# First stage of a streaming encoder layer: transposed input, ten projection units per chunk, squares on GpSimd

**Trace summary.** How to read it: one execution, slowest core, us unless ns; L and a number is a source line. 1 busy time by engine, 2 the same in 40 slices (tenths; PEclk the granted TensorE clock), 3 DMA queues, 4 the chain that set the end, 5 groups by cost and what they waited for, 6 DMA issues and landing times.

```text
span 741.3 us, 12247 instructions; the slowest of 8 cores (730.9 to 741.3 us)
## 1 busy us (share of the span) xinstructions
PE 666.0 (90%) x3868; PEld 349.8 (47%) x3868; DVE 296.9 (40%) x466; ACT 337.9 (46%) x596; POOL 171.3 (23%) x233
## 2 busy tenths in 40 slices
PE   4778787999999999986777999999986999999998
PEld 2444444555555555542322444444443555555554
DVE  2465543330003355445778344544642211221243
ACT  4376744883333333356776775767531111111100
POOL 3000001000007867230010123222310332233310
PEclk9999978999999999998999999999998999999999
DMA  8968847112120213130012343544587455443373
GB/s 202 243 185 100 118 113 118 30 29 43 30 43 15 41 18 58 15 57 1 1 22 75 58 72 57 73 73 71 87 191 206 97 122 136 105 104 57 58 184 149
DMA packets 36270, 64.08 MB, mean 86 GB/s; under 512 B 3665, under 2 KB 18193, under 8 KB 36210
## 3 DMA queue, kind: packets, MB, share of 16 engines
q0 software_dynamic: 17552, 31.27, 27.6%
q1 hardware_dynamic: 18656, 32.05, 16.1%
q10 hardware_dynamic: 2, 0.00, 0.0%
HBM read 82.39 MB, written 12.64 MB: 128 GB/s over the span
## 4 chain that ended last, share of the span: by engine, by line
PE 66%; ACT 10%; issue 8%; DMA 7%; POOL 4%; DVE 4%; ACTq 0%; SPq 0%; DVEq 0%; POOLq 0%
PE psum L965 56%; DMA ring<-wts 3%; ACT ga L699 2%; PE psum L1044 2%; ACT arena L729 2%; PE psum L1070 2%; PE psum L1074 2%; PE psum L1021 2%; ACT ga L674 2%; DMA yT<-xrx 1%; ACT ga L701 1%; PE psum L1060 1%; DMA yT<-pw_sb 1%; POOL arena L634 1%; POOL arena L638 1%
## 5 line engine op out<-in xcount | busy, mean ns | idle before, releaser
L965 PE MATMUL psum<-hT,ring 128*128 128x416 bf16 x2000 | 382.3, 346 | 13.4 <-DVE hT L810 5.0
L965 PEld LDWEIGHTS psum<-hT,ring 128*128 128x128 bf16 x2000 | 195.0, 99 | 178.8 <-issue 35.8
L585 POOL DMA_DIRECT2D ring<-wts x116 | 63.3, 548 | 321.1 <-PE psum L965 308.4
L729 ACT ACTIVATE arena<-psum 128x1024 bf16<-128x1024 f32 (+1 forms) x70 | 65.2, 932 | 27.9 <-PE psum L1044 25.6
L788 ACT ACTIVATE arena<-psum 128x416 bf16<-128x416 f32 x48 | 24.8, 517 | 111.7 <-PE psum L965 111.6
L933 DVE SCALAR_TENSOR_TENSOR arena<-arena,psum 128x416 f32<-128x416 bf16 x48 | 28.2, 588 | 105.1 <-PE psum L965 105.1
L863 DVE TENSOR_TENSOR arena<-arena 128x1024 bf16<-128x1024 bf16 (+1 forms) x70 | 46.3, 666 | 53.3 <-ACT arena L729 38.9
L965 PE MATMUL psum<-ga,ring 128*128 128x416 bf16 x320 | 64.3, 345 | 0.0
L965 PE MATMUL psum<-gp,ring 128*128 128x416 bf16 x320 | 63.0, 340 | 0.0
L965 PE MATMUL psum<-qm,ring 128*128 128x416 bf16 x320 | 58.1, 339 | 4.3 <-DVE xrx L947 1.9
L891 DVE TENSOR_TENSOR arena<-arena 128x860 f32<-128x860 f32 (+1 forms) x20 | 21.4, 1072 | 74.0 <-ACT arena L753 67.4
(11 more groups left out here) (84 smaller groups left out, 632.8 us busy)
## 6 DMA issues: line engine op xcount, KB each, us to landing
ring<-wts POOLq DMA_DIRECT2D x116, 256.0 KB, 4.7
gp<-x SPq DMA_DIRECT2D x16, 512.0 KB, 14.1
yT<-arena SPq DMA_DIRECT2D x28, 208.0 KB, 1.9
arena<-xT SPq DMA_DIRECT2D x6, 832.0 KB, 4.3
scr<-ga SPq DMA_DIRECT2D x1, 3072.0 KB, 33.6
arena<-scr SPq DMA_DIRECT2D x4, 512.0 KB, 7.8
pw_sb<-xT SPq DMA_DIRECT2D x6, 208.0 KB, 4.5
xrx<-xT SPq DMA_DIRECT2D x6, 208.0 KB, 4.4
```

The lines of the kernel that those rows point to most:

```text
L585: e.dma_start(out=ring[:, i % RING, :], in_=wts[STORED.index((typ, j))]).then_inc(w_in[i % RING], 16)
L729: e.activation(out=praw[0:nk, n % 2, :, 0:4 * nq], in_=pb01[0:nk, :, 0:4 * nq], func=AF.Exp, scale=0.125).then_inc(sc_gone, 1)
L965: ins = e.matmul(pb[b][:, 0:CH], lhsT=wb[:, kc, :], rhs=src[:, kc, cols(c)], start=(kc == 0), stop=(kc == 7))
```

**Starting point.**

| what | value |
|---|---|
| median of 3 runs | 742.37 us (738.9 to 742.82) |
| the profiled execution, its own time | 742.84 us |
| span of the profiled (slowest) core | 741.3 us, cores 730.9 to 741.3 |
| busy over the span: TensorE / ScalarE / VectorE / GpSimd | 666.0 / 337.9 / 296.9 / 171.3 us |
| TensorE busy in 0 to 25 us / 25 to 50 / 50 to 75 / 75 to 100 | 10.98 / 20.69 / 19.01 / 20.51 us |
| TensorE busy in 100 to 125 us / 125 to 150 / 165 to 200 | 18.06 / 25.00 / 35.00 us |
| mean granted TensorE clock in 100 to 125 us | 0.82 |
| first projection matmul of the first stage starts at | 27.98 us |
| a tile of x (512 KB) from issue to landing, median | 14.1 us |
| bytes moved in the first 45 us or so | 200 to 290 GB/s for most of it |

**Reference program.**

```python
def rmsnorm(x, gain):
    xf = x.astype(jnp.float32)
    y = xf * lax.rsqrt(jnp.mean(xf * xf, axis=-1, keepdims=True) + EPS)
    return (y * gain.astype(jnp.float32)).astype(x.dtype)

def branch_inputs(x, norm_gain, w_in, q_gain, k_gain):
    h = rmsnorm(x, norm_gain)                      # D_MODEL = 1024
    z = h @ w_in
    q, k, v, ag, pu, pg, ma, mp = jnp.split(z, pts, axis=-1)
    q = rmsnorm(q.reshape(B, N, N_HEADS, HEAD_DIM), q_gain)      # 16 heads of 64
    k = rmsnorm(k.reshape(B, N, N_KV_HEADS, HEAD_DIM), k_gain)   # 4 heads of 64
    v = v.reshape(B, N, N_KV_HEADS, HEAD_DIM)
    return q, k, v, ag, pu, pg, ma, mp
```

**Patch.** x is now read in the transposed layout that the last stage already used for the residual, one chunk of 1024 features by 416 tokens at a time. The mean square of a token, a sum over partitions, is a float32 matmul with a matrix of 1/1024; for chunk 0 ScalarE makes the squares and eight matmuls sum them, and for chunks 1 to 4 GpSimd makes the squares and adds the eight blocks to one in four tensor operations, and one matmul sums it. ScalarE makes Ln and Exp of the 128x416 result, and VectorE writes `hT` in eight operations per chunk; TensorE's transposes are gone. All ten units of a chunk (k0, k1, q0 to q7) run together, and head norms are done for two units at a time: two block matmuls into banks 5 and 6, one Ln and one Exp over both. k and v weights have buffers of their own outside the ring.

```diff
-    for c in range(NCH):
-        for n, (typ, i) in enumerate([("k", 0), ("k", 1), ("q", 0), ("q", 1), ("q", 2), ("q", 3)]):
-            unit(typ, i, c)
...
-    for i in range(4, 8):
-        for c in range(NCH):
-            unit("q", i, c)
+SQUARES = ((1, 0, 0, 1), (1, 1, 0, 2), (2, 0, 1, 1), (2, 1, 1, 2), (3, 0, 1, 8), (3, 1, 1, 9), (4, 0, 2, 4), (4, 1, 2, 5))
+MEANS = ((0, 6), (1, 6), (2, 1), (3, 0))
+    for p in range(4):
+        step("sq", 0, p)
+    mean(0)
+    norms(0, range(8))
     for c in range(NCH):
+        for n, (typ, i) in enumerate([("k", 0), ("k", 1)] + [("q", i) for i in range(8)]):
             unit(typ, i, c)
+            for cs, p, cw, nw in SQUARES:
+                if (cw, nw) == (c, n):
+                    step("sq", cs, p)
+                    if p == 1:
+                        step("tree", cs)
+            if (c, n) in MEANS:
+                mean(c + 1)
+            n0 = 4
+            if 0 <= n - n0 < len(TILES[c]):
+                values(TILES[c][n - n0])
+            if (c, n) in NORMS:
+                norms(c + 1, NORMS[c, n])
...
     def unit(typ, i, c):
         step("qa", typ, i, c, banks=[bk.rot(0, 5)], blocks=[(typ, i, 0)])
-        flush()
         waiting.append((typ, i, c))
+        if len(waiting) == 3:
+            step("qb", waiting.pop(0), waiting.pop(0))
...
 GpSimd
-            for i in range(4):
+            load_fixed(0)
+            e.wait_ge(x0_in[2], 16)
+            load_fixed(1)
+            for i in range(3):
                 load(i)
+            load_fixed(2)
+            load_fixed(3)
+            for i in range(3, RING):
+                load(i)
...
+                elif kind == "sq" and a[0] > 0:
+                    e.wait_ge(*full(("ms", c - 1)))
+                    e.wait_ge(x_in[2 * (c % 3) + p], 16 * (2 if c == 4 else 1))
+                    e.tensor_tensor(out=sqf[:, ks, :], in0=xbuf[c % 3][:, ks, :], in1=xbuf[c % 3][:, ks, :], op=ALU.mult).then_inc(xsq_done, 1)
+                elif kind == "tree":
+                    e.tensor_tensor(out=sqf[:, 0:2, :], in0=sqf[:, 0:2, :], in1=sqf[:, 2:4, :], op=ALU.add).then_inc(tree, 1)
+                    e.tensor_tensor(out=sqf[:, 4:6, :], in0=sqf[:, 4:6, :], in1=sqf[:, 6:8, :], op=ALU.add).then_inc(tree, 1)
+                    e.tensor_tensor(out=sqf[:, 0:2, :], in0=sqf[:, 0:2, :], in1=sqf[:, 4:6, :], op=ALU.add).then_inc(tree, 1)
+                    e.tensor_tensor(out=sqf[:, 0, :], in0=sqf[:, 0, :], in1=sqf[:, 1, :], op=ALU.add).then_inc(tree, 1)
...
 ScalarE
+                    if c == 0:
+                        e.activation(out=sqf[:, ks, :], in_=xbuf[0][:, ks, :], func=AF.Square).then_inc(xsq_done, 1)
+                    e.activation(out=rsx[:, c % 2, :], in_=pb[b][:, 0:CH], func=AF.Ln, bias=EPS).then_inc(emptied[b], 1)
+                    e.activation(out=rsx[:, c % 2, :], in_=rsx[:, c % 2, :], func=AF.Exp, scale=-0.5).then_inc(rx_done, 1)
...
+                    e.activation(out=rst[:, n % 2, :, :], in_=pb56[:, :, 0:CH], func=AF.Ln, bias=EPS).then_inc(mean_gone, 1)
+                    e.activation(out=rst[:, n % 2, :, :], in_=rst[:, n % 2, :, :], func=AF.Exp, scale=-0.5).then_inc(rs_done, 1)
...
 VectorE
+                    e.scalar_tensor_tensor(out=hT[:, k, cols(c)], in0=xbuf[c % 3][:, k, :], scalar=gain8[:, k:k + 1], in1=rsx[:, c % 2, :], op0=ALU.mult, op1=ALU.mult).then_inc(h_done, 1)
```

More of the change, by code:

```diff
@@ L21 @@
 RING = 8
-XS = 8
 GORDER = (3, 2, 1, 0)
@@ L34 @@
 NBLK = len(STORED)
+SQUARES = ((1, 0, 0, 1), (1, 1, 0, 2), (2, 0, 1, 1), (2, 1, 1, 2), (3, 0, 1, 8), (3, 1, 1, 9), (4, 0, 2, 4), (4, 1, 2, 5))
+MEANS = ((0, 6), (1, 6), (2, 1), (3, 0))
+NORMS = {(c, n): range(2 * (n - 6), 2 * (n - 5)) for c in range(2) for n in range(6, 10)}
+NORMS.update({(c, n): range(n - 4 + c, n - 3 + c) for c in range(2, 4) for n in range(4 - c, 12 - c)})
+STATIC = (("k", 0, 0), ("k", 1, 0), ("v", 0, 0), ("v", 1, 0))
 def cols(c):
@@ L89, in values, with mean, norms @@
     def values(t):
         for sq in range(1 if t < NT else 2):
[L91 to L100, removed]
+            step("v", t, sq, banks=[bk.use(7)], blocks=[("v", 0, 0), ("v", 1, 0)])
+    def mean(c):
+        step("ms", c, banks=[bk.use(7)])
+    def norms(c, ks):
+        for k in ks:
+            step("ht", c, k)
@@ L364, in build_program @@
         gaf = ga[:, :, :].rearrange("p b n -> p (b n)").bitcast(F32)
[L365 to L379, removed]
+        xbuf = [gpf[:, 8 * CH * i:8 * CH * (i + 1)].rearrange("p (k c) -> p k c", k=8) for i in range(2)]
+        xbuf.append(arena[:, AT:AT + 8 * CH].rearrange("p (k c) -> p k c", k=8))
+        fixed = arena[:, AT + 8 * CH:AT + 8 * CH + 2048].bitcast(BF16).rearrange("p (i c) -> p i c", i=4)
+        rst = gpf[:, 16 * CH:20 * CH].rearrange("p (i w c) -> p i w c", i=2, w=2)
+        sqf = gaf[:, 0:3328].rearrange("p (k c) -> p k c", k=8)
+        sqr = gaf[:, 3328:4160].bitcast(BF16).rearrange("p (i c) -> p i c", i=4)
+        rsx = gaf[:, 4160:4992].rearrange("p (i c) -> p i c", i=2)
+        kf = gaf[:, 4992:5312].rearrange("p (b c) -> p b c", b=2)
+        vo = gaf[:, 5312:6080].rearrange("p (i c) -> p i c", i=3)
+        S_sb = gaf[0:16, 6080:6464]
+        G_sb = gaf[0:32, 6464:6848]
+        tb = gaf[0:32, 6848:6864]
+        ones_f = gaf[:, 6864:6992]
+        esink = gaf[:, 6992:7072].rearrange("p (i c) -> p i c", i=5)
+        eparts = gaf[:, 7072:7088].bitcast(BF16).rearrange("p (i c) -> p i c", i=2)
         psum = es.enter_context(nc.psum_tensor("psum", [128, 8 * 512], F32))
@@ L388, in build_program @@
         w_in = [sem("w_in%d" % i) for i in range(RING)]
-        x_in = [sem("x_in%d" % i) for i in range(XS)]
+        x0_in = [sem("x0_in%d" % i) for i in range(4)]
+        x_in = [sem("x_in%d" % i) for i in range(6)]
+        fixed_in = [sem("fixed_in%d" % i) for i in range(4)]
         xr_in = [sem("xr_in%d" % i) for i in range(6)]
@@ L402, in build_program @@
         ones_done = sem("ones_done")
-        gain_done = sem("gain_done")
         esink_done = sem("esink_done")
-        stat = sem("stat")
-        hp_done = sem("hp_done")
+        xsq_done = sem("xsq_done")
+        tree = sem("tree")
+        rx_done = sem("rx_done")
+        h_done = sem("h_done")
+        mean_full = sem("mean_full")
+        mean_gone = sem("mean_gone")
         sq_done = sem("sq_done")
@@ L454, in build_program @@
             for blk in blocks:
+                if blk in STATIC:
+                    continue
                 if blk not in final_step:
@@ L461, in build_program @@
             loads_at.setdefault(final_step[order[i - RING]] + 1, []).append(i)
-        units = [a for kind, a, banks, blocks in steps if kind == "qb"]
+        units = [u for kind, a, banks, blocks in steps if kind == "qb" for u in a]
         items = [a for kind, a, banks, blocks in steps if kind == "pv"]
@@ L496, in key_tile, with x_load @@
             return kT[h, kb, SEQ + 16 * sq:SEQ + 16 * sq + 16], vv[0:16, NT + sq, g], 16
[L498 to L502, removed]
+        def x_load(e, c):
+            for p in range(2):
+                e.dma_start(out=xbuf[c % 3][:, 4 * p:4 * p + 4, :].rearrange("p k c -> p (k c)"), in_=xT[2 * c + p]).then_inc(x_in[2 * (c % 3) + p], 16)
         def residual(e, n):
@@ L509, in _ @@
         def _(e):
-            for t in range(4):
-                x_load(e, t)
+            for p in range(4):
+                e.dma_start(out=xbuf[0][:, 2 * p:2 * p + 2, :].rearrange("p k c -> p (k c)"), in_=xT[p // 2, :, (p % 2) * 2 * CH:(p % 2 + 1) * 2 * CH]).then_inc(x0_in[p], 16)
             e.dma_start(out=pars[:, :], in_=par).then_inc(par_in, 16)
-            for t in range(4, XS):
-                x_load(e, t)
+            x_load(e, 1)
+            e.wait_ge(w_in[4], 16)
+            x_load(e, 2)
             e.dma_start(out=tb, in_=rb).then_inc(rb_in, 16)
@@ L518, in _ @@
             for kind, a, banks, blocks in steps:
[L519 to L523, removed]
+                if kind == "ht":
+                    c, k = a
+                    if k == 7 and c + 3 < NCH:
+                        e.wait_ge(h_done, 8 * (c + 1))
+                        x_load(e, c + 3)
                 elif kind == "toeplitz":
@@ L607, in _ @@
                     load(i)
-                if kind == "pre":
+                if kind == "toeplitz":
+                    e.wait_ge(*full(("v", NT, 1)))
+                    e.wait_ge(*full(("qa",) + units[-1]))
+                    e.wait_ge(h_done, 8 * NCH)
+                    e.memset(U[:, 0, :, 0:16], 0.0).then_inc(halo, 1)
+                elif kind == "sq" and a[0] > 0:
+                    c, p = a
+                    ks = slice(4 * p, 4 * p + 4)
+                    e.wait_ge(*full(("ms", c - 1)))
+                    e.wait_ge(x_in[2 * (c % 3) + p], 16 * (2 if c == 4 else 1))
+                    e.tensor_tensor(out=sqf[:, ks, :], in0=xbuf[c % 3][:, ks, :], in1=xbuf[c % 3][:, ks, :], op=ALU.mult).then_inc(xsq_done, 1)
+                elif kind == "tree":
```

(120 more changed lines are left out.)

72 lines of the change are left out of this document (19 added, 53 removed).

**After the run.** Slower: a run takes 2.5% more time than it did.

The changed kernel takes 759.5 us against 741.2 us for the kernel before (medians of four runs each): ratio 1.0246, 95% interval 1.0205 to 1.0286. It is slower by about 18 us. (The range of its runs ends at 856 us because of one execution in which a die ran at a lower clock; the ratio leaves it out.) The profiled execution took 759.7 us, with a span of 758.2 us on the slowest core.

What follows compares the result with a forecast made beforehand. The first stage was held bound neither by TensorE alone nor by loads; with fewer waits, chunk 0 to 44 us, four chunks 82 us and stalls 5 to 8 us end it near 133, 27 us earlier: 716 us, range 706 to 731.

Steps and rivals of the forecast that it cites:

- The start: Chunk 0 of the first stage: x lands near 11 us, sums and roots end near 15, first unit near 20 (before: near 29).
- the stage's change is kept to the end: Behind the first stage, a string of projections keeps TensorE full, so what the stage gives, 27 us, is kept.
- four chunks of 20.5 us make 82: First stage after chunk 0, which ends at 44 us: four further chunks take 20.5 us each, 82 us.
- 5 to 8 us for stalls: First stage: stalls in the paired norms and slow clock add 5 to 8 us, so the stage ends near 133.
- 12 us a chunk under TensorE's 20: First stage: GpSimd needs about 3.1 us per half chunk of squares and 5.7 us for adds, within TensorE's time.
- The way to slower: First stage: GpSimd takes twice its time beside VectorE, sums come late, TensorE waits and drops clock: 750 us; slower 0.04.
- What the forecast counted: First stage, fewer TensorE waits: transposes' 12.9 us idle, 7.6 us ahead of values, 9.2 us ahead of projections with slow clock.

**Why the prediction was wrong.**

The forecast was 716 us, 27 us faster; measured were 759.5 us against 741.2. Point by point:

- **The start held.** The first unit was forecast near 20 us; TensorE began it at 17.7 us (28.0 us before).
- **That the stage's change is kept to the end held.** ScalarE's table load ahead of the first gate comes 15.8 us later (median of the cores) and the kernel ends 18 us later.
- **The step that failed is "four chunks of 20.5 us make 82", with 5 to 8 us for stalls.** It took TensorE's own work as the bound of a chunk. Chunks 1 to 4 took 35.4, 33.4, 27.4 and 30.4 us, 126.6 us in sum where 87 to 90 were forecast. Two costs that the change brings make most of the difference: with both taken out together the kernel took 716.3 us, 43 us less, and these chunks 90.6 us.
- **First cause, the paired head norms with one bank for the values.** The stalls of the pairs were mis-sized, and the single value bank was not looked at. VectorE takes its steps in order, so the copy of 0.41 us that empties the bank of the value projections stands behind two multiplies of a pair, and these wait for ScalarE's square of the next unit and its Ln and Exp over the pair. The bank stays full for about 3 us (in chunk 4, where GpSimd has no tensor work), and TensorE waited 1 to 3 us ahead of ten of the eighteen value groups, 17.7 us in all (twice for ScalarE's Ln of a sum in the same bank). With norms one per unit again and two value banks the kernel took 738.5 us (ratio 0.9943), chunk 4 fell from 30.4 to 22.3 us: 3.0% of the time, 22 us. Single norms with one bank took 745.9 us, so single norms are two thirds of it and the second bank one third. How much of the two thirds is the pairing and how much that a pair's norms are issued one unit later was not tried.
- **Second cause, VectorE blocked by GpSimd.** The forecast weighed GpSimd by its own time, 12 us a chunk under TensorE's 20, and found room. The time was near enough (2.96 us a square, 1.9 to 2.3 us an add). What it didn't ask is what VectorE does meanwhile: its multiplies into `hT` read two SBUF operands, and those that met GpSimd's instructions were held, one per GpSimd add, about 2.25 us apart instead of 0.64 us long; two multiplies of the same size with an operand in PSUM took 0.60 us each in the midst of it. They stand at the head of each chunk, where TensorE needs them one by one. With GpSimd's operations cut to 2 of 416 columns (the sums of chunks 1 to 4 then not those of x) the kernel took 743.8 us (ratio 0.9999): 2.5%, 18 us, and the multiplies 0.644 us each. With single norms and two value banks the same cut gave 22 us (738.5 to 716.3 us). With all of GpSimd's work, but kept from overlapping those multiplies and the sixteen-column operations that prepare the attention's sinks, it took 727.7 us. So keeping them apart gives back 11 of these 22 us; whether the rest goes to the later order that this needed or to GpSimd's work itself stays open.
- **The waits also cost clock.** The forecast had slow clock inside its 5 to 8 us. The granted clock was 0.80 to 0.86 from 50 to 125 us in the changed kernel and 1.00 with both causes removed. What this costs by itself was not measured.
- **The way to slower was named with the wrong mechanism.** It had GpSimd taking twice its time and the sums coming late, 750 us, with a chance of 0.04 for slower. GpSimd's adds of 832 columns slowed from 1.95 us to about 2.28, by 17%, and TensorE waited for none of them; VectorE's multiplies slowed by a factor of 3.5 where they stood beside these adds.
- **What the forecast counted was there, but the match is partly luck.** With GpSimd's operations cut to 2 columns, single norms and two value banks the kernel took 716.3 us and the table load came at 134 us (forecast: 716 and 133). The start, the ten units per chunk, the transposed input and the missing transposes are worth 3.4% there. That kernel is not the one forecast: it has other head norms and leaves out nearly all of GpSimd's work. The best kernel that does all the work took 727.7 us, 2.0% less than the kernel before.

The main cause of the measured outcome is thus two added serial costs in the first stage, value copies held behind paired norms in one bank (3.0%), and GpSimd's squares and adds (2.5%), which hold VectorE's multiplies where they overlap. Together, 5.9% of the time, they exceed the 3.4% that the new layout gives without them.

**What to carry to other kernels.**

Before work goes to an idle GpSimd, list the VectorE instructions that will run beside it and read two SBUF operands (or, small as they may be, copy from SBUF to SBUF): here such instructions took about as long as the GpSimd instruction beside them (four multiplies 10.51 us instead of 2.33 us), so it is their position, not GpSimd's share, that counts; multiplies with an operand in PSUM were not held (0.60 us each). Batching two units into one pair saves instructions on ScalarE (25 Ln and 25 Exp in the first stage instead of 50 each) but lengthens the path until a bank is free; follow that path step by step with the in-order queue of the engine that empties the banks, above all for a tile with one bank of its own. When a stage's sum is made of one engine's busy time, check for each bank who empties it and what stands ahead in that engine's order.

**What the runs showed of the hardware.**

- A VectorE operation on 16 columns that takes 0.16 to 0.24 us alone took 1.79 to 2.81 us beside GpSimd tensor operations of 1.95 and 2.96 us. So sixteen columns were held as long as 416. A cast from SBUF to SBUF (one operand) was held too (2.75 us). The section "Who interferes with whom" of the Trainium skill's page "SBUF — State Buffer" says that copies and casts can contend when they run in a two-port mode; the 2.75 us agree, though no row shows the mode.
- The hold is one-sided here: beside each other, GpSimd's 832-column adds went from 1.95 to 2.28 us, VectorE's multiplies of 416 columns from 0.64 to about 2.25 us, one per GpSimd add.
- GpSimd squares 1664 float32 columns in 2.96 us. VectorE's 416-column multiply takes 0.64 us with both operands in SBUF, as long as with one in PSUM (0.645), when nothing runs beside it.
